# All three mixers inside the input projection, and the output projection by row groups in 512-column slots

### What is the reference?

```python
h = rms_norm(x, g_mix[l])
proj = jnp.matmul(h, w_in[l])                       # 1024 -> 2304 columns
aq, ak, av, bu, bv, cq, ck, cv = jnp.split(proj, IN_SPLITS, axis=-1)
o_a = mixer_a(aq, ak, av, qn_a[l], kn_a[l], sinks_a[l])    # window attention, 6 query heads, 2 key heads, ALiBi, sinks
o_b = mixer_b(bu, bv, ln_b_g[l], ln_b_b[l], w_s[l], b_s[l]) # gelu(u) * (W_s . layer_norm(gelu(v)) + b_s)
o_c = mixer_c(cq, ck, cv, qn_c[l], kn_c[l], rel_bias_c[l])  # chunk attention, 6 heads, relative bias
mix = jnp.concatenate([rms_norm(o_a, go[:384]), rms_norm(o_b, go[384:640]), rms_norm(o_c, go[640:])], axis=-1)
x = x + jnp.matmul(mix, w_out[l])
h = rms_norm(x, g_ffn[l])
x = x + (swiglu(h, ...) if l % 2 == 0 else moe(h, ...))
```

### What was edited?

The columns of the input projection are reordered: queries and keys of C, queries and keys of A (heads paired), values of A and C, then B. Each attention head's values get a column of ones, so that the product with the probabilities also gives their sum. VectorE takes both tiles of a query or key slot from one bank; ScalarE takes the values and B, with the Gelu at once. TensorE's mixer work is called from within `project`, ahead of chosen (tile, row block) pairs of slots 4 to 8. B's normalisation moves to GpSimd. The output projection's slots hold 512 rows by 512 columns; the rows of C come first, then A, then B. The last turned pieces of x are worked in between the first gate matmuls of the feed-forward part.

```diff
-COL_AQ, COL_AK, COL_AV = 0, 384, 512
-COL_BU, COL_BV = 640, 896
-COL_CQ, COL_CK, COL_CV = 1152, 1536, 1920
 IN_WIDTH = 2304
-IN_BANKS = 2
-HN_STEPS = 6
+COL_CQ, COL_CK, COL_AQ, COL_AK, COL_V, COL_BV, COL_BU = 0, 384, 768, 1152, 1280, 1800, 2056
+VH = HEAD + 1
+V_HEADS = 8
+PROJ = COL_BU + 256
+QK_SLOTS = 5
+HN_STEPS = 8
 PIECES = 4
-OUT_GROUPS = ((0, COL_AQ, 384), (384, COL_BU, 256), (640, COL_CQ, 384))
+TURNS = 9
+GROUP_C, GROUP_A, GROUP_B = 0, 1, 2
+OUT_GROUPS = ((0, COL_CQ, 384), (384, COL_AQ, 384), (768, COL_BU, 256))
...
+        with (nc.sbuf_tensor("proj", [P, TILES, PROJ], F32) as proj, nc.sbuf_tensor("qkT", [P, 10, TILES * P], F32) as qkT,
+            with (nc.sbuf_tensor("cturned_h", [P, 3, TILES * P], F32R) as cturned_h,
+                  nc.sbuf_tensor("cturned_l", [P, 3, TILES * P], F32R) as cturned_l):
+            PT = qkT[:, 0:6, :].rearrange("p a n -> p (a n)").rearrange("p (n c) -> p n c", n=4)
+        vs = proj[:, :, COL_V:COL_V + V_HEADS * VH].rearrange("p t (h d) -> p t h d", d=VH)
...
# GpSimd
+                nc.gpsimd.tensor_tensor(bv, bv, r4, ALU.mult).then_inc(s["pool_b"], 1)
+                pool.wait_ge(s["pool_b"], 2 * l + 1)
+                nc.gpsimd.tensor_tensor(flat, flat, lng[:, :].unsqueeze(1).broadcast_to([P, TILES, 256]), ALU.mult)\
+                    .then_inc(s["pool_b"], 1)
+                pool.wait_ge(s["pool_b"], 2 * l + 2)
+                nc.gpsimd.tensor_tensor(flat, flat, lnb[:, :].unsqueeze(1).broadcast_to([P, TILES, 256]), ALU.add)\
+                    .then_inc(s["b_normed"], 1)
...
+                make_bias(l)
+                make_ones(l)
+                qk_scale(l, 0)
+                qk_scale(l, 1)
                 mask_params(l)
                 next_gain(3 * l + 1)
...
+                qk_scale(l, 2)
+                qk_scale(l, 3)
+                qk_scale(l, 4)
+                group_scale(l, GROUP_C)
+                normalise_b(l)
+                group_scale(l, GROUP_A)
+                group_scale(l, GROUP_B)
                 next_gain(3 * l + 2)
...
# ScalarE, in program order
+                square_qk(0)
+                high_to(base + 3)
+                square_qk(1)
+                high_to(base + 5)
+                square_qk(2)
+                high_to(base + 7)
+                warm(ACT.Exp)
+                square_qk(3)
+                act.wait_ge(s["qkg_scaled"], l + 1)
+                qk_copy(2, 0, 2, 2, 1)
+                qk_copy(3, 2, 1, 2, 2).then_inc(s["qkT_a"], 1)
...
+                high_to(base + 8)
+                exps(0)
+                exps(1)
+                exps(2)
+                square_qk(4)
+                exps(3)
+                exps(4)
+                exps(5)
+                pt_copy(0)
+                high_to(base + 9)
                 pt_copy(2)
+                act.wait_ge(s["ones_made"], l + 1)
+                take_v(5)
+                qk_copy(6, 6, 2, 0, 5).then_inc(s["qkT_a"], 1)
                 pt_copy(4)
...
+                high_to(base + 10)
+                take_v(6)
+                for n in range(CH, CH + AQ):
                     exps(n)
...
+                nc.scalar.activation(esink, esink, ACT.Exp).then_inc(s["esink_ready"], 1)
+                pt_copy(6)
+                high_to(base + 11)
+                take_b(7, COL_BV)
+                pt_copy(8)
+                act.wait_ge(s["o_ready"], 2 * l + 1)
+                square_group(GROUP_C)
                 pt_copy(10)
...
+                take_b(8, COL_BU)
+                first_turned = TURNS * l + 5
                 for t in range(TILES):
...
+                    group_high(GROUP_C, t, cturned_h, ps[:, 2 + t, 0:384], first_turned + t)
+                high_to(base + 12)
+                act.wait_ge(s["o_ready"], 2 * l + 2)
+                square_group(GROUP_A)
+                act.wait_ge(s["b_out"], BG * (l + 1))
+                square_group(GROUP_B)
                 for t in range(TILES):
...
+                    group_high(GROUP_A, t, th[:, 3:6, :], ps[:, 4 + t, 0:384], first_turned + 2 + t)
+                act.wait_ge(s["turned"], first_turned + 4)
+                nc.scalar.activation(th[:, 6:8, :], ps[:, 7, :].rearrange("p (k n) -> p k n", k=2), ACT.Copy)\
+                    .then_inc(s["turned_high"], 1)
+                high_to(after + 4)
...
# VectorE, in program order
+                take(0)
+                low_to(base + 3)
+                sum_squares(0)
+                take(1)
+                scale_qk(0)
+                sum_squares(1)
+                low_to(base + 5)
+                take(2)
+                scale_qk(1)
+                sum_squares(2)
+                low_to(base + 7)
+                dve.wait_ge(s["param_loaded"], 7 * LANDING * (l + 1))
+                nc.vector.tensor_scalar(qkg[:, 0:4:2], qkg[:, 0:4:2], HEAD ** -0.5, None, ALU.mult)\
+                    .then_inc(s["qkg_scaled"], 1)
+                scale_qk(2)
+                take(3)
+                dve.wait_ge(s["qkg_scaled"], l + 1)
+                qk_copy(4, 3, 2, 3, 3)
+                qk_copy(5, 5, 1, 3, 4).then_inc(s["qkT_d"], 1)
+                sum_squares(3)
...
+                score(0)
+                score(1)
+                score(2)
+                minus_max(0, 3)
+                low_to(base + 8)
+                take(4)
+                score(3)
+                score(4)
+                score(5)
+                minus_max(3, 6)
+                scale_qk(3)
+                sum_squares(4)
+                low_to(base + 9)
                 pt_copy(1)
...
+                scale_qk(4)
+                pt_copy(3)
+                qk_copy(7, 8, 1, 0, 6)
+                qk_copy(7, 9, 1, 1, 6, 256).then_inc(s["qkT_d"], 1)
+                low_to(base + 10)
+                for n in range(6, 10):
+                    score(n)
+                    if n == 8:
+                        pt_copy(5)
+                minus_max(6, 10)
+                score(10)
+                score(11)
+                minus_max(10, 12)
+                low_to(base + 11)
+                pt_copy(7)
+                weigh(0, COL_CQ)
+                dve.wait_ge(s["evac_a"], 4 * l + 3)
                 m4 = mean_b.rearrange("p (t g) -> p t g", t=TILES)
                 link("b_chain", nc.vector.tensor_reduce(m4, bv, AX_X, ALU.add))
                 link("b_chain", nc.vector.tensor_scalar(mean_b, mean_b, 1.0 / HEAD, None, ALU.mult))
                 link("b_chain", nc.vector.tensor_tensor(bv, bv, m4.unsqueeze(3).broadcast_to([P, TILES, BG, HEAD]),
                                                         ALU.subtract))
+                pt_copy(9)
+                norm_group(GROUP_C)
                 link("b_chain", nc.vector.tensor_tensor(centred, bv, bv, ALU.mult))
                 nc.vector.tensor_reduce(var_b.rearrange("p (t g) -> p t g", t=TILES), centred, AX_X, ALU.add)\
                     .then_inc(s["b_var"], 1)
...
+                pt_copy(11)
+                first_turned = TURNS * l + 5
+                for t in range(TILES):
+                    group_low(t, cturned_h, cturned_l, ps[:, 2 + t, 0:384], first_turned + t)
+                weigh(CH, COL_AQ)
+                low_to(base + 12)
                 dve.wait_ge(s["b_psum"], l + 1)
+                dve.wait_ge(s["evac_a"], 4 * l + 4)
                 for g in range(BG):
                     u = proj[:, :, COL_BU + g * HEAD:COL_BU + (g + 1) * HEAD]
...
+                    nc.vector.scalar_tensor_tensor(u, ps[:, 6, :].rearrange("p (t c) -> p t c", t=TILES)[:, :, g * HEAD:(g + 1) * HEAD],
                                                    bs[:, g:g + 1], u, ALU.add, ALU.mult).then_inc(s["b_out"], 1)
...
+                norm_group(GROUP_A)
                 for t in range(TILES):
...
+                    group_low(t, th[:, 3:6, :], tl[:, 3:6, :], ps[:, 4 + t, 0:384], first_turned + 2 + t)
+                norm_group(GROUP_B)
+                dve.wait_ge(s["turned_high"], first_turned + 4)
+                nc.vector.tensor_tensor(tl[:, 6:8, :], ps[:, 7, :].rearrange("p (k n) -> p k n", k=2),
+                                        th[:, 6:8, :].bitcast(F32), ALU.subtract).then_inc(s["turned_ready"], 1)
+                low_to(after + 4)
...
# TensorE
+            def out_part(j, c, t, ks):
+                for k in ks:
+                    xh, xl = (cturned_h, cturned_l) if k < 3 else (th, tl)
+                    rows = slice(t * P, (t + 1) * P)
+                    m = three(ps[:, (2 if c == 0 else 0) + t, :], xh[:, k, rows], xl[:, k, rows],
+                              four(high_at, j)[:, k % 4, :], four(low_at, j)[:, k % 4, :], k == 0, k == KD - 1)
+                    if k % 4 == 3:
                         m.then_inc(s["tile0_done" if t == 0 else "slot_used"], 1)
...
+                inside = {
+                    4: {(0, 0): [turn_c], (1, 0): score_(0, 1, 2, 3)},
+                    5: {(0, 0): score_(4, 5), (0, 4): turn_(0, 1), (1, 2): turn_(2), (1, 6): [turn_a]},
```

(138 more changed lines are left out.)

536 lines of the change are left out of this document (203 added, 333 removed).

### Where does the old version spend its time?

One profiled execution on the slowest core, in us unless ns is written; L12 is line 12 of the kernel. 1 busy time (PEld: TensorE's weight loads), 2 busy tenths in 40 slices (PEclk: granted clock), 3 DMA queues, 4 the chain that ended last, 5 costly groups with the idle time before them and its releaser, 6 DMA issues.

```text
span 1481.1 us, 20277 instructions
## 1 busy us (share of the span) xinstructions
PE 1433.1 (97%) x7586; PEld 1219.0 (82%) x7586; DVE 1137.0 (77%) x932; ACT 937.1 (63%) x839; POOL 95.4 (6%) x137
## 2 busy tenths in 40 slices
PE   7989999999987999999999999999999999998998
PEld 6979999989886888888888888888888888887886
DVE  6665644456766988898898898888889888888785
ACT  5453533345545777777777677767777777776673
POOL 3120000001113800000000000000000000000000
PEclk9989999999988999999999999999999999999999
DMA  9415554554322999999889899998988989899893
GB/s 381 178 39 207 178 192 171 188 180 159 114 75 94 387 363 344 375 339 364 334 351 367 311 373 365 339 377 336 367 325 360 368 327 396 325 348 360 295 362 127
DMA packets 59495, 423.64 MB, mean 286 GB/s; under 512 B 6817, under 2 KB 6817, under 8 KB 8625
## 3 DMA queue, kind: packets, MB, share of 16 engines
q1 hardware_dynamic: 57856, 416.83, 74.3%
q0 software_dynamic: 1584, 6.08, 1.2%
HBM read 421.84 MB, written 1.05 MB: 286 GB/s over the span
## 4 chain that ended last, share of the span: by engine, by line
PE 94%; DVE 2%; ACT 1%; issue 1%; DMA 0%; POOL 0%; DVEq 0%; SPq 0%; ACTq 0%
PE ps L1307 29%; PE ps L1309 29%; PE ps L1308 29%; PE ps L1591 2%; PE ps L1557 1%; PE ps L1391 1%; PE ps L1378 1%; PE ps L1567 0%; PE ps L1317 0%; PE ps L1615 0%; ACT work L584 0%; PE ps L1438 0%; DVE turned_l L861 0%; PE ps L1616 0%; PE ps L1370 0%
## 5 line engine op out<-in xcount | busy, mean ns | idle before, releaser
L1213 DVE TENSOR_TENSOR low<-raw,high 128x2048 fp32r<-128x2048 f32 x309 | 702.4, 2289 | 127.7 <-ACT high L774 126.4
L774 ACT ACTIVATE high<-raw 128x2048 fp32r<-128x2048 f32 x310 | 595.0, 1919 | 188.0 <-PE ps L1309 152.9
L1307 PE MATMUL ps<-high,item_h 128*128 128x512 f32 x904 | 361.6, 400 | 5.5 <-issue 5.5
L1309 PE MATMUL ps<-high,item_l 128*128 128x512 f32 x904 | 357.9, 396 | 0.0
L1308 PE MATMUL ps<-low,item_h 128*128 128x512 f32 x840 | 332.4, 396 | 0.0
L1307 PE MATMUL ps<-high,part_h 128*128 128x512 f32 x528 | 209.2, 396 | 0.8 <-DVE part_l L1118 0.8
L1309 PE MATMUL ps<-high,part_l 128*128 128x512 f32 x528 | 208.6, 395 | 0.0
L1308 PE MATMUL ps<-low,part_h 128*128 128x512 f32 x528 | 208.5, 395 | 0.0
L1307 PEld LDWEIGHTS ps<-high,item_h 128*128 128x128 f32 x904 | 171.0, 189 | 44.1 <-issue 6.1
L1309 PEld LDWEIGHTS ps<-high,item_l 128*128 128x128 f32 x904 | 170.6, 189 | 40.3
L1308 PEld LDWEIGHTS ps<-low,item_h 128*128 128x128 f32 x840 | 158.8, 189 | 36.0
(11 more groups left out here) (211 smaller groups left out, 1481.0 us busy)
## 6 DMA issues: line engine op xcount, KB each, us to landing
raw<-in_w_down_e SPq DMA_DIRECT2D x112, 1024.0 KB, 5.0
raw<-in_w_gate_e SPq DMA_DIRECT2D x104, 1024.0 KB, 4.9
raw<-in_w_up_e SPq DMA_DIRECT2D x104, 1024.0 KB, 4.9
raw<-in_w_in SPq DMA_DIRECT2D x18, 1024.0 KB, 7.0
raw<-in_w_gate_d SPq DMA_DIRECT2D x11, 1024.0 KB, 4.9
raw<-in_w_up_d SPq DMA_DIRECT2D x11, 1024.0 KB, 4.9
raw<-in_w_down_d SPq DMA_DIRECT2D x11, 1024.0 KB, 4.9
raw<-in_w_out SPq DMA_DIRECT2D x8, 1024.0 KB, 4.9
```

Of the source, the lines that this page charges most:

```text
L774: nc.scalar.activation(high[:, split_place(j), :], raw_at(j), ACT.Copy)\
L1213: nc.vector.tensor_tensor(low_at(j), raw_at(j), high[:, split_place(j), :].bitcast(F32), ALU.subtract)\
L1307: nc.tensor.matmul(out_, xh, wh, start=start, stop=False)
L1309: return nc.tensor.matmul(out_, xl, wh, start=False, stop=stop)
```

### What were the times without the change?

| | before |
|---|---|
| median of 3 runs | 1481.55 us |
| profiled execution, its own time | 1483.15 us |
| its span | 1481.1 us |
| mean granted clock | 0.982 |
| TensorE busy (matmul) | 1433.1 us (97%) |
| VectorE busy | 1137.0 us (77%) |
| ScalarE busy | 937.1 us (63%) |
| GpSimd busy | 95.4 us (6%) |
| chain that ended last | PE 94%, DVE 2%, ACT 1%, issue 1% |

### What did the forecast say?

TensorE was taken to bound the kernel; 18.7 us from layer 0 and 14.2 us from layer 1, at most 33 us, less 11 us of new waits, gave 22 us net and 1459 us, between 1448 and 1471 us.

### Faster or slower?

The edit cost 1.4% of the run time.

The changed kernel takes 1501.39 us (median of 4 runs, 1500.86 to 1509.93) beside 1481.56 us before. The ratio is 1.0144, with a 95% interval of 1.0104 to 1.0184: about 20 us slower. The predicted 1459 us, with a range of 1448 to 1471 us, lies on the wrong side.

The account below looks back on a forecast made before the run.

Parts of the forecast that it names:

- TensorE bounds the kernel and a change in the mixer stages reaches the end: Whole kernel: TensorE holds 94% of the chain of waits, so savings in the two mixer stages should reach the end.
- the small matmuls would get shorter: Layer 0 input stage: of 36.4 us of mixers, 23.8 us are work that stays; clock and idle time go.
- new waits would be 5.5 us for each layer: Mixer stages: late chains now stop the in-order projection on TensorE, costing 5.5 us per layer, 11 us in all.
- idle time and low clock would be given back: Input stages: dense matmuls recover 8.8 us clock and 3.8 us idle in layer 0, 6.9 and 2.8 us in layer 1.
- dense matmuls keep their step of 0.12 us: Layer 0 input projection: 432 matmuls of 256 columns start every 0.12 us, 51.8 us in all.
- the output projection's 5.2 us of idle time would go: Layer 0 output stage of 31.9 us: its 5.2 us of idle time counted among the 18.7 us given back.
- The gain of 0.9 us from matmuls of 512 columns: Layer 0 output stage: 192 matmuls of 256 columns (23.0 us) become 96 of 512 (22.1 us), 0.9 us less.
- The 4.5 us of gain that the prediction took for layer 1: Layer 1 output stage: an assumed saving of 4.5 us, part of that layer's 14.2 us.
- The strongest way to the other side: VectorE and GpSimd chains hold TensorE 18 us per layer, clock stays low: about 1486 us; chance of any slower outcome 0.03.

### Why was the prediction wrong?

The main cause of the measured outcome: TensorE now stands still in the input stage (the input projection with the mixers in it, up to the first matmul of the output projection) for 17.3 us in layer 0 and 15.4 us in layer 1, where the kernel before waited 3.7 us in each. Links of the mixers' chains stand behind slot conversions and copies in the programs of VectorE and ScalarE, which are worked in order. With five such places reordered (the bias, one scale behind a conversion, a second scale, the weighing of C, and the rounding of C's turned rows) and TensorE's program untouched, the kernel took 1476.1 us, beside 1482.8 us of the kernel before on that chip: the whole loss of 20 us was in the order of the helpers, and the change, once fed, is worth 6.6 us.

The measured time is 42 us above the forecast of 1459 us. Term by term, over both layers: waits in the input stages were to grow by 4.4 us (11 us of new ones, some of them meant for the output projections, and 6.6 us of idle time given back) and grew by 25.2 us. The low clock was to give back 15.7 us there, and small and dense matmuls together took 4.0 us less. The output projections were to give 10.6 us and gave 1.9 us. These misses are 20.8, 11.7 and 8.7 us, 41.2 of the 42 us.

- **That TensorE bounds the kernel and a change in the mixer stages reaches the end: right.** The rest of the kernel kept its length within 0.3 us, and the stages' growth of 19.3 us (21.2 us in the input stages, less 1.9 us in the output projections) is the 18.9 us of the span but for 0.4 us.
- **That the small matmuls would get shorter: right, but less than the numbers look.** They fell from 61.3 to 46.1 us over both layers. Of the 15.2 us, 6.0 us only moved: the gate of B (its product with W_s) went to the output projection and takes 1.7 us there in each layer. The prediction had 23.8 us of small work stay in layer 0, and 23.1 us were measured; that is in part luck, as the gate was gone from it and part of the rest still ran at half clock. With the helpers reordered it was 21.0 us.
- **That new waits would be 5.5 us for each layer: wrong, and this is the step that turned the sign.** They were 17.3 and 15.4 us, with 2.2 and 4.5 us more in the output projections. The prediction took VectorE's load as a share (58 us of work in 76 us of room) and named the danger, but did not lay the order of the programs against time. VectorE was in fact less busy in the stage than before (54.3 us) and idle for long stretches; a link was late because a conversion stood ahead of it that itself waited for ScalarE, for 7.3 us in one case. A share of busy time says nothing on this.
- **That idle time and low clock would be given back: wrong as a consequence.** The granted clock stayed at 0.90 in layer 0 and was 0.93 in layer 1 (0.92 before), since the three longest stalls of each layer (8.6, 3.2 and 2.3 us in layer 0) came with a stretch at half clock: after the stall of 8.6 us the matmuls started every 0.21 us, not 0.12. The stalls of 0.8 and 2.0 us did not. The 8.8 us that the prediction had for the clock of layer 0 were also not all in the mixers: 1.5 us lay in the first projection slot, where they stayed. With all five edits the recorded clock was 0.98 and 0.99; in layer 0 the record leaves out a stretch of 5.7 us at a step of 0.21 us, and with it the clock would be about 0.95, an estimate from these 5.7 us and the 85.9 us of the stage. Of the 25.9 us by which both input stages then shrank, 18.0 us are waits, and the remaining 7.9 us lie in matmuls that ran closer together.
- **That dense matmuls keep their step of 0.12 us: missed, and left out of the sum.** They took 11.2 us more over both layers: 4.7 us in slow stretches, and 6.7 us in the steps just behind and just ahead of small matmuls. With all five edits and a clock of 0.99 in layer 1, 3.9 us in that layer were still left. 1.0 us of them lies in its first 1.7 us, at a granted clock of 0.50. The rest is about 3.1 us beside 21 places where small matmuls stand between dense ones, so about 0.15 us for each. The kernel before had 4 such places.
- **That the output projection's 5.2 us of idle time would go: half right.** It went to 2.2 us in layer 0, and the stage gained 2.5 us. In layer 1 it went to 4.5 us and the stage lost 0.7 us: the router needs all of the turned x, so the last pieces cannot hide behind the feed-forward matmuls as in layer 0. The gain of 0.9 us from matmuls of 512 columns was there in both layers (23.5 us for 192 became 22.6 us for 96), but the gate of B, which the prediction had nowhere, added 1.7 us in each. The 4.5 us of gain that the prediction took for layer 1 were not there.
- **The strongest way to the other side, chains that hold TensorE at every slot from the fifth on, 18 us in each layer: in the main, this is what happened.** Of the 17.3 us in layer 0, 11.7 us were waits for the scaled queries and keys at the fifth and sixth slot, and 4.3 us waits for the weighing and the turning of C further on. This way was given 1486 us, and all outcomes slower than the kernel before a chance of 0.03. Its sum does not come out. By the prediction's own terms the gains without the clock are 17.2 us (3.8, 5.2 and 0.9 us in layer 0, 2.8 and 4.5 us in layer 1), and 36 us of waits against them give 1500 us. That this comes so near to the measured 1501 us is in part luck: the output projections gave 8.7 us less and the dense matmuls took 11.2 us more, while the small ones took 15.2 us less and the waits grew by 4.2 us less than that.

Which part of the chain mattered had to be measured. The bias on GpSimd looked like the culprit, as 8.7 us of work ahead of the first root, but moving it alone took 2 us off one stall, and the kernel was 1.05% slower than the kernel before where the changed kernel was 1.44% slower; the intervals of the two ratios overlap. Moving the scale of one slot ahead of two conversions as well gave 1494.3 us (0.74% slower). Taking GpSimd out of this chain on top of these two, with a reciprocal on VectorE in place of the root, gave 1495.0 us and a new wait of 2.5 us one link later. Only with three links further on in front as well did the kernel fall below the kernel before. Even there the waits did not all go: the three that the edits aimed at fell by 14.4 us over both layers, and waits for the turned queries, keys and probabilities (up to 2.1 us each) took 5.0 us back. How much each of the three last edits is worth alone was not measured.

### What carries over to other kernels?

Before small work is moved into a dense stream on an engine that works in order, write down for each link that the stream will wait for what stands ahead of it in the program of its own engine, and what that in turn waits for; work that is due later (here conversions of slots needed about 30 to 45 us on) belongs behind the link. A long idle stretch of a helper just ahead of a conversion, with the main engine waiting on an operation behind that conversion, is the sign to look for. When such a change comes out slower, reorder the helpers before the overlap is given up: here the same TensorE program was 20 us slower than the kernel before, and 6.6 us faster with five operations of the helpers moved.

### What did the runs show of the hardware?

- A GpSimd operation on 8 numbers for each partition took 0.20 us (scale and add) and 1.67 us (power) alone, and 1.68 to 2.17 us and 3.56 to 3.59 us while VectorE ran conversions (tensor_tensor of 128x2048 with both inputs in SBUF, 2.29 us each). The times fit a wait for the running conversion to end: a scaling that began at 41.70 us ended at 43.38 us, 0.06 us behind the first of two conversions, and the power operation ended 1.5 us behind the second. With VectorE's scale put ahead of the conversions, the same two operations had the short times.
- GpSimd took 1.17 us for one scaling of 128x384 floats, and 2.43 us for the one that began while a conversion ran; one that had begun 0.14 us ahead of this conversion took 1.17 us, and the conversion 2.50 us. The six scalings lasted 8.7 us.
- A stall can cost more than its length. In a stall of 8.6 us the granted clock of TensorE fell to half (1.00 to 42 us, 0.50 from 43 us), and it stayed there for the next stretch of matmuls (0.50 from 47.9 to 52.0 us). A stall of 3.15 us, in the kernel with all five edits, was followed by steps of 0.21 us in layer 0 (45.8 to 47.7 us) and by none in layer 1.
- Each place with small matmuls between dense ones took about 0.15 us beside the matmuls' own steps.
- The recorded clock can miss a slow stretch: in the kernel with all five edits the matmuls of 256 columns started every 0.21 us from 14.7 to 20.4 us, and every 0.12 us behind it, while the granted clock read 1.00 throughout.
